# The instruction orders of a decoder block up to the MLP, arranged anew on eight cores

## What was changed

The lists of TensorE, ScalarE, VectorE and GpSimd up to the MLP hold the same steps as before in another order. On GpSimd the diagonal product, which was the first part of `prep c 1`, is a step of its own (`diag c`), and `diag 1` stands ahead of `rung 0 3`, the query ends of tile 0. The list of TensorE is shown whole, those of ScalarE and VectorE in the lines around three places.

```diff
 PE_FIRST = steps_of("""
-    first, hist 2, hist 3, gT 0, hist 4, z 0, gT 1, hist 5, z 1, decay 0, decay 1, hist 6, gT 2, hist 7, decay
-    2, decay 3, z 2, hist 8, gT 3, hist 9, decay 4, z 3, decay 5, hist 10, gT 4, hist 11, z 4, decay 6, decay 7,
-    hist 12, gT 5, hT 0, hT 1, hist 13, z 5, hT 2, hT 3, gown, k 0, gT 6, decay 8, decay 9, k 1, z 6, decay 10,
-    k 2, k 3, q 0, decay 11, q 1, q 2, decay 12, decay 13, z 7, q 3, pt 0 0, pt 0 1, rung 0 0, pt 1 0, pt 1 1,
-    rung 0 1, pt 2 0, pt 2 1, rung 0 2, pt 3 0, pt 3 1, rung 0 3, pt 4 0, rung 1 0, pt 4 1, rung 1 1, pt 5 0, pt
-    5 1, rung 1 2, pt 6 0, pt 6 1, rung 1 3, pt 7 0, pt 7 1, v 0 0, v 0 1, kT, v 0 2, v 0 3, v 1 0, v 1 1, v 1
-    2, mT 0, mT 1, v 1 3, mT 2, mT 3, km 0, su, km 1, o 0, km 2, o 1, km 3, vm 0, vm 1, vm 2, vm 3, xq 0, xq 1,
-    xq 2, xq 3, score 0, r 0, score 1, r 1, pT 0, r 2, pv 0, pT 1, r 3, pv 1, r 4, oT 0 0, r 5, oT 1 0, r 6, r
-    7, out 0 4, oT 0 1, out 0 5, oT 1 1, out 1 4, out 1 5, out 0 0, out 0 1, out 0 2, out 0 3, out 1 0, uT 0,
-    out 1 1, uT 1, out 1 2, out 1 3, up_half 0, up_half 1, uT 2, uT 3, up_half 2, up 0, up 1, up 2, up 3, up 4,
+    first, hist 2, hist 3, gT 0, hist 4, z 0, gT 1, hist 5, z 1, hist 6, gT 2, decay 0, decay 1, hist 7, z 2,
+    decay 2, decay 3, hist 8, gT 3, hist 9, decay 4, z 3, decay 5, hist 10, gT 4, hist 11, decay 6, decay 7, z
+    4, hist 12, hT 0, hT 1, gT 5, hist 13, hT 2, hT 3, z 5, k 0, gown, gT 6, decay 8, decay 9, k 1, decay 10, z
+    6, decay 11, k 2, k 3, q 0, q 1, q 2, decay 12, decay 13, z 7, q 3, pt 0 0, pt 0 1, rung 0 0, pt 1 0, pt 1
+    1, rung 0 1, pt 2 0, pt 2 1, rung 0 2, pt 3 0, pt 3 1, rung 0 3, pt 4 0, pt 4 1, rung 1 0, rung 1 1, pt 5 0,
+    pt 5 1, pt 6 0, rung 1 2, pt 6 1, pt 7 0, pt 7 1, v 0 0, rung 1 3, kT, v 0 1, v 0 2, v 0 3, v 1 0, mT 0, mT
+    1, v 1 1, mT 2, v 1 2, mT 3, v 1 3, km 0, su, km 1, km 2, km 3, vm 0, vm 1, o 0, o 1, vm 2, vm 3, xq 0, xq
+    1, xq 2, xq 3, r 0, score 0, score 1, r 1, pT 0, r 2, pT 1, pv 0, pv 1, oT 0 0, r 3, r 4, r 5, oT 1 0, oT 0
+    1, r 6, r 7, out 0 4, out 0 5, oT 1 1, out 1 4, out 1 5, out 0 0, out 0 1, out 0 2, out 0 3, out 1 0, out 1
+    1, uT 0, uT 1, out 1 2, out 1 3, up_half 0, uT 2, uT 3, up_half 1, up_half 2, up 0, up 1, up 2, up 3, up 4,
     down 0 0, up 5, down 0 1, up 6, down 1 0, up 7, down 1 1""")
 
 ACT_FIRST = steps_of("""
...
-    13, hT 2, hT 3, high 25, log 5, high 26, high 27, kd 8, gT 6, kd 9, gT 7, kd_hi 7, high 28, log 6, high 29,
-    37, pt 1 1, prep 0 2, high 38, high 39, pt 2 1, prep 0 3, high 40, high 41, pt 3 1, rung 0 3, prep 1 1, high
-    42, high 43, pt 4 1, prep 1 2, high 44, high 45, pt 5 1, prep 1 3, high 46, high 47, pt 6 1, rung 1 3, high
...
+    hT 2, hT 3, keys 13, kd_hi 7, high 26, high 27, log 5, kd 8, gT 6, kd 9, gT 7, high 28, kd_hi 8, high 29,
+    37, pt 1 1, prep 0 2, high 38, high 39, high 40, pt 2 1, prep 0 3, high 41, rung 0 3, prep 1 1, high 42, pt
+    3 1, high 43, high 44, pt 4 1, high 45, prep 1 2, high 46, high 47, pt 5 1, pt 6 1, high 48, high 49, prep 1
...
 DVE_FIRST = steps_of("""
...
-    kd_lo 4, mean 11, mean 12, mean 13, log 4, kd 6, own_rows, kd_lo 5, kd 7, low 23, low 24, kd_lo 6, sum 4, gT
-    5, hT 0, hT 1, log 5, hT 2, hT 3, low 25, sum 5, low 26, gT 6, own_k 0, own_k 1, low 27, log 6, gT 7, low
...
-    low 40, low 41, pt 3 1, rung 0 3, prep 1 1, low 42, rung 1 0, low 43, pt 4 1, rung 1 1, prep 1 2, low 44,
...
-    score 0, low 70, r 0, score 1, low 71, r 1, low 72, r 2, pv 0, low 73, r 3, pv 1, low 74, r 4, oT 0 0, low
...
+    11, gT 4, own_rows, kd_lo 4, log 4, kd 6, mean 12, low 23, kd_lo 5, low 24, sum 4, kd 7, hT 0, hT 1, gT 5,
+    mean 13, hT 2, hT 3, log 5, low 25, low 26, sum 5, gT 6, own_k 0, own_k 1, kd_lo 6, low 27, kd 8, kd_lo 7,
...
+    low 41, pt 2 1, rung 0 3, prep 1 1, pt 3 1, rung 1 0, low 42, low 43, low 44, pt 4 1, rung 1 1, prep 1 2,
...
+    low 70, score 0, r 0, score 1, r 1, r 2, low 71, pv 0, pv 1, low 72, r 3, low 73, r 4, oT 0 0, low 74, r 5,
...
 POOL_FIRST = steps_of("""
     mean 0, mean 1, mean 2, mean 3, mean 4, mean 5, mean 6, mean 7, mean 8, own_norm, mean 9, mean 10, mean 11,
-    mean 12, mean 13, prep 0 1, prep 0 2, prep 0 3, rung 0 3, prep 1 1, prep 1 2, prep 1 3, rung 1 3, v 1 0, o
-    0, o 1, y 0 0, y 1 0, y 0 1, y 1 1""")
+    mean 12, mean 13, diag 0, prep 0 1, prep 0 2, prep 0 3, diag 1, rung 0 3, prep 1 1, prep 1 2, prep 1 3, rung
+    1 3, v 1 0, o 0, o 1, y 0 0, y 1 0, y 0 1, y 1 1""")
...
                 elif what == "prep":
-                    c, rung = step[1:]
-                    if rung == PAIRS:
-                        diagonal(c)
-                    rung_queries(c, rung)
+                    rung_queries(*step[1:])
+                elif what == "diag":
+                    diagonal(step[1])
                 elif what == "rung" and step[2] == RUNGS - 1:
                     query_ends(step[1])
```

More of the change, by code:

```diff
@@ L130 @@
     high 0, high 1, high 2, high 3, high 4, high 5, high 6, high 7, high 8, high 9, high 10, high 11, high 12,
[L131 to L134, removed]
@@ L135 @@
-    4, norm 13, kd 6, kd 7, high 23, high 24, kd_hi 5, kd_hi 6, keys 11, log 4, gT 5, hT 0, hT 1, keys 12, keys
-    13, hT 2, hT 3, high 25, log 5, high 26, high 27, kd 8, gT 6, kd 9, gT 7, kd_hi 7, high 28, log 6, high 29,
-    high 30, own_q 0, kd_hi 8, kd_hi 9, high 31, own_q 1, kd 10, high 32, kd 11, kd_hi 10, own_q 2, kd_hi 11, kd
-    12, kd 13, high 33, high 34, log 7, high 35, kd_hi 12, kd_hi 13, own_q 3, pt 0 1, high 36, prep 0 1, high
-    37, pt 1 1, prep 0 2, high 38, high 39, pt 2 1, prep 0 3, high 40, high 41, pt 3 1, rung 0 3, prep 1 1, high
@@ L140 @@
-    42, high 43, pt 4 1, prep 1 2, high 44, high 45, pt 5 1, prep 1 3, high 46, high 47, pt 6 1, rung 1 3, high
[L141 to L148, removed]
+    norm 0, high 13, norm 1, high 14, norm 2, keys 0, keys 1, norm 3, gT 0, keys 2, keys 3, high 15, high 16, gT
@@ new lines @@
+    1, norm 4, norm 5, keys 4, log 0, norm 6, keys 5, high 17, high 18, norm 7, log 1, kd 0, gT 2, norm 8, kd 1,
+    own_norm, keys 6, high 19, high 20, keys 7, kd 2, kd 3, log 2, kd_hi 0, norm 9, norm 10, kd_hi 1, gT 3, high
+    21, keys 8, kd_hi 2, keys 9, kd 4, norm 11, high 22, kd 5, log 3, high 23, gT 4, kd_hi 3, kd_hi 4, norm 12,
+    keys 10, keys 11, kd 6, kd 7, kd_hi 5, high 24, log 4, high 25, keys 12, hT 0, hT 1, norm 13, gT 5, kd_hi 6,
+    hT 2, hT 3, keys 13, kd_hi 7, high 26, high 27, log 5, kd 8, gT 6, kd 9, gT 7, high 28, kd_hi 8, high 29,
@@ new lines @@
+    high 30, log 6, own_q 0, kd 10, kd 11, high 31, high 32, own_q 1, own_q 2, kd_hi 9, kd 12, kd_hi 10, high
+    33, kd_hi 11, kd 13, kd_hi 12, own_q 3, high 34, high 35, kd_hi 13, log 7, pt 0 1, high 36, prep 0 1, high
+    37, pt 1 1, prep 0 2, high 38, high 39, high 40, pt 2 1, prep 0 3, high 41, rung 0 3, prep 1 1, high 42, pt
+    3 1, high 43, high 44, pt 4 1, high 45, prep 1 2, high 46, high 47, pt 5 1, pt 6 1, high 48, high 49, prep 1
+    3, pt 7 1, high 50, high 51, high 52, high 53, rung 1 3, kT, v 0 3, v 1 0, mT 0, high 54, high 55, mT 1, mT
@@ new lines @@
+    2, mT 3, high 56, high 57, v 1 3, km 0, high 58, high 59, high 60, km 1, high 61, high 62, high 63, km 2,
+    high 64, o 0, km 3, high 65, high 66, xq 0, vm 3, high 67, xq 1, o 1, high 68, high 69, xq 2, high 70,
+    o_norm 0, xq 3, o_norm 1, score 0, r 0, score 1, pT 0, r 1, r 2, high 71, pT 1, pv 0, pv 1, high 72, high
+    73, r 3, r 4, high 74, high 75, r 5, high 76, high 77, r 6, r 7, high 78, high 79, high 80, y 0 0, y 1 0,
+    high 81, y 0 1, high 82, y 1 1, high 83, high 84, high 85, high 86, high 87, uT 0, uT 1, high 88, high 89,
@@ L150 @@
+    high 90, uT 2, uT 3, high 91, high 92, up 0, high 93, up 1, up 2, high 94, high 95, high 96, up 3, up 4, up
+    5, high 97, high 98, high 99, high 100, high 101, high 102, up 6, up 7""")
 DVE_FIRST = steps_of("""
     low 0, low 1, low 2, low 3, low 4, low 5, low 6, low 7, low 8, low 9, low 10, low 11, low 12, mean 0, low
-    13, low 14, mean 1, mean 2, mean 3, gT 0, low 15, log 0, low 16, mean 4, gT 1, sum 0, log 1, low 17, low 18,
-    mean 5, mean 6, kd 0, sum 1, gT 2, kd 1, mean 7, log 2, kd_lo 0, low 19, kd 2, low 20, kd_lo 1, mean 8, sum
@@ L154 @@
-    2, own_norm, gT 3, kd 3, kd_lo 2, mean 9, mean 10, log 3, low 21, low 22, sum 3, kd 4, kd_lo 3, kd 5, gT 4,
-    kd_lo 4, mean 11, mean 12, mean 13, log 4, kd 6, own_rows, kd_lo 5, kd 7, low 23, low 24, kd_lo 6, sum 4, gT
-    5, hT 0, hT 1, log 5, hT 2, hT 3, low 25, sum 5, low 26, gT 6, own_k 0, own_k 1, low 27, log 6, gT 7, low
-    28, own_k 2, kd 8, kd_lo 7, own_k 3, low 29, low 30, kd 9, sum 6, low 31, kd_lo 8, kd 10, kd_lo 9, low 32,
-    kd 11, kd_lo 10, log 7, kd 12, low 33, low 34, kd_lo 11, kd 13, low 35, kd_lo 12, kd_lo 13, sum 7, prep 0 1,
@@ L159 @@
-    pt 0 1, low 36, low 37, rung 0 0, rung 0 1, prep 0 2, low 38, pt 1 1, low 39, pt 2 1, rung 0 2, prep 0 3,
```

(26 more changed lines are left out.)

## The program it belongs to

```python
h = rms_norm(x, norm_mix)
m = rms_norm(mem, norm_mem)
q, k, v, g_lr, r, xq = split_cols(h @ w_in, SPLITS)     # 512, 512, 1024, 16, 1024, 512 columns
log_alpha = log_sigmoid(g_lr @ w_gate2 + b_gate) / 16   # 4 heads, dk 128, dv 256
# causal recurrence: S_t = diag(exp(log_alpha_t)) S_{t-1} + k_t^T v_t,  o_t = q_t S_t
o = rms_norm(chunked_gated_linear_attention(q * dk ** -0.5, k, v, log_alpha), out_gain) * silu(r)
km, vm = split_cols(m @ w_kv)
y_mem = softmax(xq @ km^T * 128 ** -0.5) @ vm           # 4 heads
x = x + concatenate([o, y_mem]) @ w_out
u = relu(rms_norm(x, norm_mlp) @ w_up)
out = rms_norm(x + (u * u) @ w_down, final_norm)
```

## Where the time went without the edit

| | before |
|---|---|
| median of three timed runs | 597.07 us |
| the three timed runs | 559.19, 597.07, 623.66 us |
| profiled execution, its own time | 558.97 us |
| span of the profiled execution, slowest core | 557.2 us |
| spans of the eight cores | 556.2 to 557.2 us |
| TensorE busy (PE) | 545.3 us, 98% of the span |
| VectorE (DVE) | 351.6 us, 63% |
| ScalarE (ACT) | 298.4 us, 54% |
| GpSimd (POOL) | 49.1 us, 9% |
| TensorE's share of the chain that ended last | 86% |

### Its profile

One profiled execution on the slowest core, in us unless ns is written; L12 is line 12 of the kernel. 1 busy time (PEld: TensorE's weight loads), 2 busy tenths in 40 slices (PEclk: granted clock), 3 DMA queues, 4 the chain that ended last, 5 costly groups with the idle time before them and its releaser, 6 DMA issues.

```text
span 557.2 us, 9059 instructions; the slowest of 8 cores (556.2 to 557.2 us)
## 1 busy us (share of the span) xinstructions
PE 545.3 (98%) x3510; PEld 495.3 (89%) x3510; DVE 351.6 (63%) x533; ACT 298.4 (54%) x497; POOL 49.1 (9%) x56
## 2 busy tenths in 40 slices
PE   9999999999999999999999999999999999999995
PEld 9999999899788788889989997899898989899983
DVE  4467889898866773356245766567555555555555
ACT  5579988567333342345555545436545454544442
POOL 0011011000224251000100003000000000000002
PEclk9999999999999999999999999999999999999998
DMA  8888484444132220953265356756666566656512
GB/s 220 299 266 235 144 231 148 121 133 132 55 102 88 78 76 2 266 187 114 76 188 154 114 152 173 224 170 174 196 182 197 172 187 189 197 178 196 179 36 75
DMA packets 25785, 87.82 MB, mean 158 GB/s; under 512 B 3118, under 2 KB 3374, under 8 KB 25488
## 3 DMA queue, kind: packets, MB, share of 16 engines
q1 hardware_dynamic: 25744, 87.26, 51.9%
HBM read 86.20 MB, written 1.05 MB: 157 GB/s over the span
## 4 chain that ended last, share of the span: by engine, by line
PE 86%; DVE 4%; DMA 3%; SPq 2%; ACT 2%; issue 1%; POOL 1%; POOLq 0%; DVEq 0%; ACTq 0%
PE banks L1343 26%; PE banks L1349 26%; PE banks L1348 26%; DMA x_rows<-in_hist_rows 3%; PE banks L1496 1%; SPq L547 1%; PE banks L1431 1%; PE banks L1443 1%; PE banks L1611 1%; POOL queries L630 1%; PE banks L1589 1%; PE banks L1563 1%; PE banks L1561 1%; PE banks L1420 1%; DVE soft L1015 0%
## 5 line engine op out<-in xcount | busy, mean ns | idle before, releaser
L960 DVE TENSOR_TENSOR w_lo<-raw,w_hi 128x1024 fp32r<-128x1024 f32 (+1 forms) x140 | 174.9, 1255 | 102.3 <-ACT w_hi L684 100.9
L684 ACT ACTIVATE w_hi<-raw 128x1024 fp32r<-128x1024 f32 (+1 forms) x140 | 145.3, 1044 | 81.7 <-PE banks L1343 76.4
L1343 PE MATMUL banks<-m_hi,w_hi 128*128 128x256 f32 x288 | 82.3, 286 | 0.0
L1348 PE MATMUL banks<-m_lo,w_hi 128*128 128x256 f32 x288 | 81.2, 282 | 0.0
L1349 PE MATMUL banks<-m_hi,w_lo 128*128 128x256 f32 x288 | 81.0, 281 | 0.0
L1343 PE MATMUL banks<-wk_hi,w_hi 128*128 128x264 f32 x224 | 64.6, 288 | 0.6 <-DVE w_lo L960 0.5
L1349 PE MATMUL banks<-wk_hi,w_lo 128*128 128x264 f32 x224 | 63.5, 284 | 0.0
L1348 PE MATMUL banks<-wk_lo,w_hi 128*128 128x264 f32 x224 | 63.4, 283 | 0.0
L1343 PEld LDWEIGHTS banks<-m_hi,w_hi 128*128 128x128 f32 x288 | 54.3, 188 | 1.6 <-DVE m_lo L973 0.4
L1348 PEld LDWEIGHTS banks<-m_lo,w_hi 128*128 128x128 f32 x288 | 54.2, 188 | 1.3
L1349 PEld LDWEIGHTS banks<-m_hi,w_lo 128*128 128x128 f32 x288 | 54.2, 188 | 0.0
(11 more groups left out here) (191 smaller groups left out, 1024.3 us busy)
## 6 DMA issues: line engine op xcount, KB each, us to landing
raw<-in_weights SPq DMA_DIRECT2D x112, 512.0 KB, 4.6
x_rows<-in_hist_rows SPq DMA_DIRECT2D x14, 512.0 KB, 6.7
raw<-in_hist_features SPq DMA_DIRECT2D x16, 448.0 KB, 3.8
raw<-in_hist_columns SPq DMA_DIRECT2D x12, 512.0 KB, 8.4
first_raw<-in_key_weights SPq DMA_DIRECT2D x8, 264.0 KB, 6.9
first_raw<-in_first_columns SPq DMA_DIRECT2D x4, 256.0 KB, 6.2
xres<-in_own_rows SPq DMA_DIRECT2D x1, 1024.0 KB, 8.8
mem_rows<-in_mem SPq DMA_DIRECT2D x1, 1024.0 KB, 5.9
```

The costliest lines, as they stand in the source:

```text
L684: return nc.scalar.activation(to, source, ACT.Copy, **more)
L960: return nc.vector.tensor_tensor(to, a, b, ALU.subtract)
L1343: first = pe.matmul(to, left[0], right[0], start=start, stop=False)
L1348: pe.matmul(to, left[0], right[1], start=False, stop=False)
```

## A guess before measuring

TensorE was taken to bound the kernel at nearly every point, 545.29 of 557.20 us busy. 558.97 less 2.8 for three waits plus 0.5 for new ones gave about 556.7 us, between 554.0 and 560.5.

## Measured

Change in run time: -1.0%.

| | before | after |
|---|---|---|
| median of the six timed runs | 559.82 us | 553.99 us (553.57 to 554.53) |
| the same without 597.07 and 623.66 us | 559.48 us | 553.99 us |
| ratio after / before | | 0.990, 95% interval 0.989 to 0.991 |
| span of the profiled execution, slowest core | 557.2 us | 551.8 us |
| PE busy | 545.3 us | 543.4 us |

The kernel is 5.5 us faster, 1.0%, by the medians of the second row.

A forecast was written before the change was run, and what follows sets the result against it.

The forecast's parts named there:

- three waits: TensorE's waits for h_lo (1.2 us), queries of `rung 1 1` (1.0) and first sums (0.6) should go, together 2.8 us.
- The busy time should stay: TensorE's 545.29 us busy should stay, as no multiplication is added or removed and the same work is issued in another order.
- bound of 5.0 us: Rearrangement up to the MLP works on at most 5.0 us of TensorE's idle time, 0.9% of the span.
- Moving GpSimd's diagonal is worth little by itself: Ahead of `rung 1 1`: GpSimd's diagonal product was not the last of the 1.0 us wait for queries; moving it gains little.
- The reason given for the queries: VectorE and ScalarE take `rung 0 3` and `rung 1 1`'s preparation ahead of evicting `pt 3 1`, so the 1.0 us wait goes.
- allowance of 0.5 us for new waits: Added 0.5 us for new waits at places where the new order leaves less cover, such as the softmax.
- The softmax's cover of 4.6 us: Between `score 0` and `pT 0`, 4.6 us are left for the softmax instead of 7.5, as `r 0` now comes earlier.

## Review

### Why the prediction had the direction and missed half of the size

The forecast was 556.7 us, 2.3 under the profiled execution of 558.97; measured were 553.99 us, 5.5 under the 559.48 before and 0.01 below the low end of the range (554.0).

- That TensorE bounds the kernel nearly everywhere, and that the change removes waits and no work, held. The main cause of the gain is that TensorE no longer waits for VectorE in the first 142 us: with the old orders up to the first outer product alone put back, that product started 3.3 us later and the stretch behind it was 0.5 us longer, 3.8 of the 5.95 us that the stretches up to the last matmul gained together.
- The forecast counted three waits by the idle time that the profile shows: 1.2 us for h_lo, 1.0 for the queries of tile 1's first rung and 0.6 for the first sums, 2.8 together. All three went, but this term was too small. The slowest core of the profile had the smallest wait for the sums; the others had 0.7 to 0.9. And in starts of TensorE waits are longer than their idle: around h_lo the starts lay 1.50 us apart where 0.11 is usual, 1.39 us lost for 1.23 shown as idle. In starts the three are worth 3.9 us on a core with a usual wait for the sums.
- Five more waits went that the forecast did not count, worth 1.9 us in starts: for gate parts (0.44), for the low part of the keys at the end of the first outer product (0.41), and for low parts in the memory keys (`km 0`, 0.32), ahead of `out 0 0` (0.44) and ahead of `up 0` (0.31). Only 0.53 us of them are shown as idle.
- "The busy time should stay" failed, and with it the bound of 5.0 us on what the change could reach. Busy time fell from 545.3 to 543.4 us with the same matmuls, because a matmul's modelled end lies some 0.16 us behind the start of the next one: that much of each wait counts as busy, and a shorter wait shows no idle. Of the 5.8 us that the eight waits are worth in starts on one core, 2.1 count as busy. With the late orders put back, the part from the state update to the last matmul took 0.67 us more, and only 0.21 of it were idle.
- "Moving GpSimd's diagonal is worth little by itself" failed. In the kernel before it ran over VectorE's `key_dec` and stretched that from 0.68 to 1.24 us, on the path to the queries. The diagonal moved alone, in the kernel before, took 0.56 us off the path and halved TensorE's wait.
- The reason given for the queries, that the outer product `pt 3 1` is evicted later, failed too: putting that eviction back ahead of the rung in the changed kernel cost 0.00 us. What counted, beside the diagonal, was VectorE's split of the next history chunk, which ran over GpSimd's query products and stretched them from 2.64 to 3.49 us. Put back to that place in the changed kernel, it cost 0.65 us. In the changed kernel it waits for tile 1's diagonal, which TensorE makes later.
- Of the allowance of 0.5 us for new waits the changed orders used about 0.3. The softmax's cover of 4.6 us between the scores and their transposes was enough; 0.19 us went in the memory attention's value products behind them.

That the time still lies at the edge of the range is in part luck, as nothing in the prediction provides for waits that count as busy, nor for the five small ones. The waits for gate parts, for the keys and for the memory keys were read from the traces and not undone one by one, nor were those for h_lo and the sums.

The Trainium skill, page "SBUF — State Buffer", section "Who interferes with whom", states that a VectorE instruction with two SBUF inputs contends with a GpSimd instruction that reads SBUF, while one with at most one such input, outside VectorE's two-port modes, does not. The traces agree: `key_dec` and the split read two tensors and collided (1.24 us for 0.68, 1.62 for 1.07), while the eviction of `pt 3 1`, with one input in PSUM, took 0.74 us beside query products that took 2.64.

### What to carry to other kernels

A share of 98% busy does not bound what an order of steps can give: compare the starts of the matmul engine's instructions with their usual spacing, not only its idle time, as short waits can hide whole behind modelled ends. Compare sums of spacings too: an instruction that seems to hold the next may itself have started early. When a step of one engine takes longer than its twins elsewhere in the trace, look for what ran on the other engine at that moment; moving an instruction that is on no path can shorten one that is. A number that comes out does not prove its reason: the late orders, put back, cost the 0.6 us that was expected of six more changes between kinds of products, but by waits. Undo a change by stretches and read each stretch from start to start on every core: parts of 0.1 us could be told apart here, where whole times spread by 1 us.

### What the runs showed of the hardware

- GpSimd's products and VectorE's instructions with two inputs in SBUF slowed each other, and here the one that began second paid: a split that began 0.11 us behind the second query product took 1.63 us in place of 1.07 while that product kept its 0.79, and the third product, begun during the split, took 1.30 in place of 0.46. The three took 2.64 us with no split beside them and 3.49 with one.
- Going back from plain float32 products to split products (the matmuls of high and low parts) cost TensorE nothing that shows: from the last score's start to the second split product's start were 0.34 us, one score (0.22) and one split product of 256 columns (0.12).
